# Twenty merge gate groups computed during the recurrence and kept in DRAM, one ring of PSUM banks, and an opening by quarters of the tokens

**Profiler page.** The page is one execution under the profiler, slowest core; times in us unless marked ns, Lnnn a source line. Parts: engine busy times, 40 slices in busy tenths (PEclk is TensorE's granted clock), DMA queues, the critical chain, the costliest instruction groups (busy, mean ns, idle before and its releaser), DMA issues.

```text
span 4363.3 us, 48224 instructions; the slowest of 8 cores (4342.4 to 4363.3 us)
## 1 busy us (share of the span) xinstructions
PE 3962.8 (91%) x19224; PEld 1777.3 (41%) x19224; DVE 2030.7 (47%) x1760; ACT 1585.5 (36%) x1451; POOL 265.1 (6%) x509
## 2 busy tenths in 40 slices
...
GB/s 170 38 62 37 104 108 90 108 127 159 95 34 53 69 38 82 104 110 128 154 71 43 56 74 25 93 115 117 146 130 50 52 44 75 22 107 83 70 117 85
DMA packets 125898, 376.02 MB, mean 86 GB/s; under 512 B 20976, under 2 KB 41456, under 8 KB 124656
## 3 DMA queue, kind: packets, MB, share of 16 engines
...
## 4 chain that ended last, share of the span: by engine, by line
PE 75%; ACT 9%; DVE 8%; issue 5%; DMA 2%; SPq 0%; DVEq 0%; ACTq 0%; POOL 0%; POOLq 0%
PE ps_all L523 25%; PE ps_all L549 14%; PE ps_all L478 10%; PE ps_all L500 5%; PE ps_all L383 4%; PE ps_all L412 4%; PE ps_all L469 3%; PE ps_all L396 3%; PE ps_all L490 2%; ACT L77 2%; DVE x L1107 2%; ACT rb L730 1%; ACT rb L810 1%; DVE rb L1040 1%; ACT h L691 1%
## 5 line engine op out<-in xcount | busy, mean ns | idle before, releaser
L523 PE MATMUL ps_all<-h,slot_o 128*128 128x512 bf16 x5376 | 1171.8, 379 | 6.8 <-DMA slot_o<-wi 4.8
L523 PEld LDWEIGHTS ps_all<-h,slot_o 128*128 128x128 bf16 x5376 | 522.4, 98 | 632.3 <-issue 11.1
L549 PE MATMUL ps_all<-uv,slot_d 128*128 128x512 bf16 x2048 | 462.9, 379 | 0.0
L1152 DVE TENSOR_TENSOR uv<-silu,ps_all 128x1024 bf16<-128x1024 f32 x128 | 156.3, 1221 | 638.8 <-PE ps_all L523 564.4
L478 PE MATMUL ps_all<-h,slot_a 128*128 128x512 bf16 x2048 | 452.4, 379 | 0.0
L780 ACT ACTIVATE silu<-ps_all 128x1024 f32<-128x1024 f32 x176 | 180.2, 1024 | 650.2 <-PE ps_all L523 634.4
L412 PE MATMUL ps_all<-conv,lru 128*128 128x512 bf16 x896 | 256.1, 430 | 91.1 <-ACT rb L730 91.1
L704 ACT ACTIVATE sq<-x 128x1024 f32<-128x1024 f32 x112 | 118.4, 1057 | 589.1 <-DVE x L1107 589.1
L730 ACT ACTIVATE rb<-ps_all,der 128x1024 f32<-128x1024 f32 x256 | 273.5, 1108 | 107.5 <-PE ps_all L412 99.9
L549 PEld LDWEIGHTS ps_all<-uv,slot_d 128*128 128x128 bf16 x2048 | 200.3, 98 | 241.7
L478 PEld LDWEIGHTS ps_all<-h,slot_a 128*128 128x128 bf16 x2048 | 199.8, 98 | 240.0
...
## 6 DMA issues: line engine op xcount, KB each, us to landing
...
```

The lines of the kernel that those rows point to most:

```text
L523: ins = pe.e.matmul(ps[qq], lhsT=K.slot2[s][:, w, k, :], rhs=K.hq(k, 2 * hf + qq), start=k == 0, stop=k == 7)
L549: ins = pe.e.matmul(ps[qq], lhsT=K.slotd[s][:, j, :], rhs=K.uvt(j)[:, qq * QW:(qq + 1) * QW], start=j == 0, stop=j == NJ - 1)
L1152: dve.e.tensor_tensor(out=halves(K.uvt(j)), in0=halves(K.silu[:]), in1=K.pair("uv", l, hf, j), op=ALU.mult).then_inc(K.vec.sem, K.vec.tick ...
```

**Starting point.**

| | us |
|---|---|
| median of 3 runs | 4363.04 (4360.76 to 4554.6) |
| the profiled execution | 4364.61 |
| its span, slowest core (core 5) | 4363.3 |
| the other cores' spans | 4342.4 to 4358.3 |
| PE busy in the span | 3962.8 (91%) |
| DVE busy | 2030.7 (47%) |
| ACT busy | 1585.5 (36%) |
| mean granted TensorE clock, core 5 | 0.964 |

**Task.**

```python
h = rmsnorm(x, norm1_g) * (1.0 + scale1) + shift1
z = h @ w_in + b_in                      # x_r 1024, y_r 1024, x_f 512, merge gates 2 x 1024
g = jax.nn.sigmoid(z[..., 2 * D_RNN + D_FNET:])
g_a = g[..., :D_MODEL]
g_b = g[..., D_MODEL:]
x_r = depthwise_conv(x_r, conv_w, conv_b)
rec, hf_last, hb_first = rglru_bidir(x_r, ...)   # two gates per direction, exp, sqrt, a scan forward and one backward
out_a = (rec * jax.nn.gelu(y_r)) @ w_lru_out
out_b = fourier_mix(x_f, on_grid) @ w_fnet_out
mixed = (g_a * out_a + g_b * out_b) @ w_out
x = x + gate1 * mixed
h2 = rmsnorm(x, norm2_g) * (1.0 + scale2) + shift2
uv = h2 @ ffn_w_in
x = x + gate2 * ((jax.nn.silu(uv[..., :D_FF]) * uv[..., D_FF:]) @ ffn_w_out)
```

**Patch.** Five of the eight tiles (m = 0 to 4), 20 groups of merge gates, are computed as fills inside the eight steps. ScalarE writes each tanh to one of two buffers, SyncE stores it in DRAM, and in the merge the pair for one tile and half is read back into one of four pairs of buffers that the recurrence has left. These gates' weights come through two small buffers; the merge's ring loads for tiles 0 to 4 are cut to the 8 blocks that are left. The merge goes in the order 0, 5, 1, 2, 6, 3, 4, 7, and two gate groups of tile 5 stand between the two kinds of product of tile 0. The bank pairs form one ring of four everywhere, the order within a step changes on all engines, and the gelu of a step is finished in that step. The first layer's first half of x is loaded, squared, summed and normed by quarters, and the second half's squares come after the first projections. The reload of x's first half for the residual waits for the last four reads of kept gates.

```diff
-ADA_MERGE = {0: [6], 1: [7], 2: [8], 3: [9, 10], 4: [11], 5: [12, 13], 6: [14], 7: [15]}
+MG = 5
+MERGE = [0, 5, 1, 2, 6, 3, 4, 7]
+KEPT = [(m_, w_, p_) for m_ in range(MG) for w_ in range(2) for p_ in range(2)]
+FRESH = [m_ for m_ in MERGE if m_ >= MG]
+
+
+ADA_MERGE = {5: [6, 7], 1: [8], 2: [9], 6: [10, 11], 3: [12], 4: [13], 7: [14, 15]}
 
 
 def ada_in_merge(l, m):
-    return ADA_MERGE[m] if l == 0 else []
+    return ADA_MERGE.get(m, []) if l == 0 else []
 
...
-    for m_ in range(8):
+    for m_ in MERGE:
         es.append(("merge", m_))
         es += [("ada", l_, b_) for b_ in ada_in_merge(l_, m_)]
     es += [("wout", p_, m_) for p_ in range(2) for m_ in range(4)]
...
-FILL_1 = {0: [("xf", 4)], 1: [("xf", 6)], 2: [("s1", 2), ("s1", 3)], 3: [("fold", 0), ("fold", 1)], 4: [("s2", 0, 0), ("s2", 0, 1)]}
-FILL_2 = {0: [("xf", 5)], 1: [("xf", 7)], 2: [("s1", 4), ("s1", 5)], 4: [("s2", 1, 0), ("s2", 1, 1)],
-          6: [("mg", 0, 0, 0), ("mg", 0, 0, 1)], 7: [("mg", 0, 1, 0), ("mg", 0, 1, 1)]}
-FILL_3 = {1: [("s1", 0), ("s1", 1)], 2: [("s1", 6), ("s1", 7)], 3: [("fold", 2), ("fold", 3)],
-          4: [("s2", g_, f_) for g_ in range(2, 4) for f_ in range(2)]}
+
+FILL_1 = {0: [("mg", 0)], 1: [("mg", 1)], 2: [("mg", 2)], 4: [("s2", 0, 0), ("s2", 0, 1)], 5: [("mg", 6)], 6: [("mg", 10)], 7: [("mg", 15)]}
+FILL_R = {6: [("mg", 11), ("mg", 12)], 7: [("mg", 16), ("mg", 17)]}
+FILL_2 = {0: [("xf", 4), ("xf", 5)], 1: [("xf", 6), ("xf", 7)], 2: [("s1", s_) for s_ in range(2, 6)], 3: [("fold", r_) for r_ in range(4)],
+          4: [("s2", g_, f_) for g_ in range(1, 3) for f_ in range(2)], 5: [("mg", 7)]}
+FILL_3 = {1: [("s1", 0), ("s1", 1)], 2: [("s1", 6), ("s1", 7), ("mg", 3)], 3: [("mg", 4), ("mg", 5)],
+          4: [("s2", 3, 0), ("s2", 3, 1)], 5: [("mg", 8), ("mg", 9)],
+          6: [("mg", 13), ("mg", 14)], 7: [("mg", 18), ("mg", 19)]}
 
 
 def on_act(f):
 
-    return f[0] == "mg" or (f[0] in ("s1", "fold") and f[1] % 2 == 0) or (f[0] == "s2" and f[2] == 0)
+    if f[0] == "s1":
+        return f[1] not in (3, 5)
+    if f[0] == "fold":
+        return f[1] % 2 == 0
+    return f[0] == "mg" or (f[0] == "s2" and f[1] in (0, 3))
+
+
+def in_step(i):
+
+    return FILL_1.get(i, []) + FILL_R.get(i, []) + FILL_2.get(i, []) + FILL_3.get(i, [])
+
+
+def gate_buffer(n):
+
+    return 0 if n < 2 else n % 2
 
...
+        self.gd = nc.dram_tensor("mg", [MG, 2, 2, 128, PW], F32, kind="Internal").ap()
...
+        self.sqh = [*self.sqb, *[at("sqb%d" % (2 + i), [128, PW], b_f + 8192 + 2048 * i, BF16) for i in range(4)]]
         self.accb = at("accb", [128, PW], b_n + 16384, BF16)
         self.ta = [self.r, self.acc]
         self.tb = [at("tb0", [128, PW], b_n + 4096), self.sq]
+        self.gst = [self.r, self.acc]
+        self.mgw = [at("mgw%d" % i, [128, 8, 128], b_n + (16384, 6144)[i], BF16) for i in range(2)]
...
+        self.kept = [[at("kept%d_%d" % (i, w), [128, PW], b_x0 + 8192 * (0, 2, 1, 3)[i] + 4096 * w) for w in range(2)] for i in range(4)]
...
-    turn = {"all": 0, "gate": 0, "fill": 0}
-
-    def take(ring, signal, *key):
-
-        members = {"all": (0, 1, 2, 3), "gate": (0, 1), "fill": (2, 3)}[ring]
-        p = members[turn[ring] % len(members)]
-        turn[ring] += 1
+    turn = [0]
+
+    def take(signal, *key):
+
+        p = turn[0] % 4
+        turn[0] += 1
         if p in free:
             pe.wait_ge(free[p][0], *free[p][1])
         free[p] = (signal, key)
@@ -341,25 +372,33 @@
...
 
-    def stat_first(pr):
-
-        ps = take("all", K.act, "ln", 0, 0, pr)
+    def stat_quarter(q):
+
+        ps = take(K.act, "ln0", q)
         for m in range(8):
-            pe.wait_ge(K.act, "sq0", pr, m)
+            pe.wait_ge(K.act, "sqq", q, m)
+            ins = pe.e.matmul(ps[0], lhsT=K.onesb[:], rhs=K.sqb[m % 2][:, 0:QW], start=m == 0, stop=m == 7)
+            ins.then_inc(K.mm.sem, K.mm.tick("sqq", q, m))
+
+    def stat_half():
+
+        ps = take(K.act, "ln", 0, 0, 1)
+        for m in range(8):
+            pe.wait_ge(K.act, "sqh", m)
             for qq in range(2):
-                ins = pe.e.matmul(ps[qq], lhsT=K.onesb[:], rhs=K.sqb[m % 2][:, qq * QW:(qq + 1) * QW], start=m == 0, stop=m == 7)
-            ins.then_inc(K.mm.sem, K.mm.tick("sq0", pr, m))
-        K.mm.also("stat", 0, 0, pr)
+                ins = pe.e.matmul(ps[qq], lhsT=K.onesb[:], rhs=K.sqh[m % 6][:, qq * QW:(qq + 1) * QW], start=m == 0, stop=m == 7)
+            ins.then_inc(K.mm.sem, K.mm.tick("sqh", m))
+        K.mm.also("stat", 0, 0, 1)
 
     def ada(l, b, w, landed, *key):
 
         pe.wait_ge(landed, *key)
-        ps = take("all", K.vec, "ada", l, b)
+        ps = take(K.vec, "ada", l, b)
         for i in range(3):
             for k in range(8):
                 ins = pe.e.matmul(ps[0][:, i:i + 1], lhsT=w[:, i * 8 + k, :], rhs=K.csb[:, k:k + 1], start=k == 0, stop=k == 7)
...
     def merge_gate(l, m, p, w):
         s = K.slot_of(l, "merge", m)
         pe.wait_ge(K.ld[s], l, "merge", m)
-        ps = take("all" if m > 0 else "fill", K.act, "mg", l, m, p, w)
+        ps = take(K.act, "mg", l, m, p, w)
         for qq in range(2):
             for k in range(8):
                 ins = pe.e.matmul(ps[qq], lhsT=K.slot3[s][:, 8 + 8 * w + k, :], rhs=K.hq(k, 2 * p + qq), start=k == 0, stop=k == 7)
         ins.then_inc(K.mm.sem, K.mm.tick("mg", l, m, p, w))
 
+    def kept_gate(l, n):
+
+        m, w, p = KEPT[n]
+        b = gate_buffer(n // 2)
+        pe.wait_ge(K.mgl[b], l, n // 2)
+        ps = take(K.act, "mg", l, m, p, w)
+        for qq in range(2):
+            for k in range(8):
+                ins = pe.e.matmul(ps[qq], lhsT=K.mgw[b][:, k, :], rhs=K.hq(k, 2 * p + qq), start=k == 0, stop=k == 7)
+        ins.then_inc(K.mm.sem, K.mm.tick("mg", l, m, p, w))
+
     def merge_b(l, m, p):
+        pe.wait_ge(K.ld[K.slot_of(l, "merge", m)], l, "merge", m)
         pe.wait_ge(K.act, "fold", l, 2)
         pe.wait_ge(K.vec, "fold", l, 3)
-        pe.wait_ge(K.act, "s2", l, 3, 0)
-        pe.wait_ge(K.vec, "s2", l, 3, 1)
-        ps = take("all", K.vec, "mb", l, m, p)
+        pe.wait_ge(K.vec, "s2", l, 2, 1)
+        pe.wait_ge(K.act, "s2", l, 3, 1)
+        ps = take(K.vec, "mb", l, m, p)
         for qq in range(2):
             q = 2 * p + qq
...
@@ -492,7 +543,7 @@
 
     def merge_a(l, m, p):
         s = K.slot_of(l, "merge", m)
-        ps = take("all", K.vec, "ma", l, m, p)
+        ps = take(K.vec, "ma", l, m, p)
         for qq in range(2):
             q = 2 * p + qq
             for k in range(8):
@@ -504,7 +555,7 @@
         s = K.slot_of(l, "wout", p, m // 2)
         pe.wait_ge(K.ld[s], l, "wout", p, m // 2)
         pe.wait_ge(K.vec, "mix", l, 7, p)
-        ps = take("all", K.vec, "res", l, 0, p, m)
+        ps = take(K.vec, "res", l, 0, p, m)
         for qq in range(2):
             q = 2 * p + qq
             for k in range(8):
...
 
...
+                for qq in range(2):
+                    raw(l, i + 2, w, qq)
+            else:
+                beside(l, FILL_R[i][w:w + 1])
+        for p in range(2):
+            gate(l, i, 1, 1, p)
         beside(l, FILL_2.get(i, []))
         if more:
             for p in range(2):
-                conv(l, i + 2, p, "fill")
-        beside(l, FILL_3.get(i, []))
-        if i > 0:
-            gelu(l, i, 0)
+                conv(l, i + 2, p)
+        if i == 4:
+            beside(l, FILL_3[4])
+        for p in range(2):
+            if (i, p) != (0, 0):
+                gelu(l, i, p)
+        if i != 4:
+            beside(l, FILL_3.get(i, []))
         if i + 1 < 8:
             for p in range(2):
                 gate(l, i + 1, 0, 0, p)
-        gelu(l, i, 1)
 
     pe.wait_ge(K.gp, "consts")
-    stat_first(0)
...
         if l == 0:
-            stat_first(1)
-        for c in range(2):
-            for qq in range(2):
-                raw(l, c, 0, qq, "all")
+            stat_quarter(1)
+        for qq in range(2):
+            for c in range(2):
+                raw(l, c, 0, qq)
         if l > 0:
             stat(l, 0, 1)
         for t in range(4):
             xf(l, t, 0)
             xf(l, t, 1)
-        gelu(l, 0, 0, "all")
-        for c in range(2):
-            for qq in range(2):
-                raw(l, c, 1, qq, "all")
+        if l == 0:
+            stat_half()
+        gelu(l, 0, 0)
+        for qq in range(2):
+            for c in range(2):
+                raw(l, c, 1, qq)
         for c in range(2):
             for p in range(2):
-                conv(l, c, p, "all")
+                conv(l, c, p)
         for p in range(2):
             gate(l, 0, 0, 0, p)
         for i in range(8):
             step(l, i)
-        for m in range(8):
-            if m == 0:
+        for m in MERGE:
+            if m == MERGE[0]:
                 for p in range(2):
                     merge_b(l, m, p)
+                for w in range(2):
+                    merge_gate(l, MERGE[1], 0, w)
                 for p in range(2):
```

(260 more changed lines are left out.)

68 lines of the change are left out of this document (28 added, 40 removed).

**After the run.** The edit saved 5.1% of the run time.

| | before | after |
|---|---|---|
| median, us | 4362.48 (4 runs) | 4144.73 (4 runs, 4129.62 to 4487.71) |
| ratio to before | | 0.9491, 95% interval 0.9432 to 0.9549 |
| slowest span of the profiled execution | 4363.3 | 4130.4 |
| PE busy, core 5 | 3962.8 | 3882.9 |
| PE idle, core 5 | 400.5 | 247.5 |

The kernel is 5.1% faster, some 222 us by the ratio. In some executions of most kernels here the cores of one die or of both were granted a lower clock (4487.71 us above, up to 4998.27 us for the kernel before), so ratios and stages are compared only between executions and cores where that was not so. Of the 232.9 us between the two spans, 153 are less idle time of TensorE and 80 are less busy time for the same 19224 matmuls, that is, a higher granted clock (0.979 in the mean instead of 0.964).

What follows compares the result with a forecast made beforehand. No engine was taken as full in the steps, while TensorE fills the merge. The terms gave 4363 - 226 - 20 - 10 = 4107, say 4110 us, 8 times in 10 between 4055 and 4190.

Steps and rivals of the forecast that it cites:

- the moved groups, 226 us: Merge to steps: sixteen groups of 3.53 us per layer fit 69 us of TensorE idle, saving 226 us over four layers.
- order, ring and clock, 20 us: Steps: a possible full clock, set against groups not fitting holes and stores holding the ring, leaves 20 us gain.
- the opening, 10 us gained: Opening: starting on a quarter of the tokens gives about 10 us, estimated from TensorE's 67.8 us wait for squares.
- The path to no gain: Steps: ScalarE, awaiting a gate's store, holds the ring; each group adds 3.53 us; near 4353 us; within 2% had 0.05.

**Why the total was right and three of its terms were not.**

**The main cause.** The kernel became 5.1% faster because the new order within the steps and the single ring of bank pairs took TensorE's waits out of the recurrence steps, which also raised the granted clock, and because moving matmul groups into the steps then paid. Six kernels separate the three. (A group is 16 matmuls, one tile of one merge gate for one half of the tokens; the steps held four groups per layer before and hold twenty after.) First all four layers, us, as the mean of cores 0 to 3; steps and merges are taken from the first start of their matmuls:

| order in the step | bank rings in the steps | gate groups in the steps of a layer | steps | merges | sum | whole core |
|---|---|---|---|---|---|---|
| old | two | 4 | 1175.6 | 782.0 | 1957.6 | 4352.2 |
| old | two | 20 | 1385.7 | 562.8 | 1948.4 | 4356.3 |
| new | two | 4 | 1106.9 | 778.4 | 1885.3 | 4301.3 |
| new | two | 20 | 1287.1 | 529.2 | 1816.2 | 4221.5 |
| new | one | 4 | 990.2 | 808.1 | 1798.4 | 4208.8 |
| new | one | 20 | 1149.4 | 560.7 | 1710.0 | 4115.8 |

Then the second layer of core 1, with TensorE's idle time in the steps and the clock granted in them:

| order | rings | groups | steps | PE idle | clock | merge | sum |
|---|---|---|---|---|---|---|---|
| old | two | 4 | 295.7 | 55.5 | 0.90 | 194.6 | 490.3 |
| old | two | 20 | 340.7 | 50.6 | 0.93 | 143.4 | 484.1 |
| new | two | 4 | 274.9 | 45.1 | 0.93 | 196.9 | 471.8 |
| new | two | 20 | 319.9 | 38.4 | 0.95 | 130.1 | 450.0 |
| new | one | 4 | 248.6 | 28.7 | 0.97 | 198.6 | 447.2 |
| new | one | 20 | 288.5 | 17.6 | 0.98 | 138.0 | 426.5 |

The first row of each is the kernel before, the last the changed kernel; all but the first have the new opening. In the steps and merges, with four groups in the steps, the new order gives 72.3 us and the single ring 86.9; the sixteen groups then give 88.4. That is 247.6 us, and the opening takes 10.8 of them back on these cores. In the old order with two rings the same sixteen groups gave 9.2 us in the steps and merges, less than the new opening lost: the slowest core took 4389.33 us against 4365 to 4366 of the kernel before. In the new order with two rings they gave 69.1, so the order makes most of the difference and the single ring the rest. (The places of the groups in the step differ between the two orders as well.)

**What the prediction said of the moved groups, 226 us.** It took 16 groups of 3.53 us per layer out of a merge that TensorE fills, and let them vanish in 69 us of idle per layer. The first half held: the merges became 215 us shorter on the slowest core. The second half was wrong: idle time is not room. The 69 us were read in a stretch that starts 15 us before the steps and ends 53 us behind them; in the steps themselves TensorE was idle for 55, less than the 56.5 us of the groups. And with the groups moved alone, it stayed idle for 50.6 us in the second layer's steps where it had been for 55.5, and over the four layers a group lengthened the steps by 3.3 us. Of that idle time the largest single part stood before the recurrence gates, where the program order puts TensorE in front of a bank that ScalarE still has to empty, and it hardly changed. In the second layer of core 1, before and with the groups moved alone:

```profile
PE ps_all L412 <- ACT rb L730: 22.8, 12, 3.8
PE ps_all L450 <- ACT rb L803: 20.1, 9, 3.8
```

The rest is many small waits, most of them of the Fourier work or right behind it, none over 4.1 us. That a group put elsewhere in the step leaves a wait as it is fits these numbers; it wasn't tested wait by wait. In the new order a group cost 2.8 us of its 3.53 with two rings and 2.5 with one.

**What it said of order, ring and clock, 20 us.** This term was mis-sized: 159 us in the steps and merges. In the second layer the steps became 47.1 us shorter at equal work. Of these, 26.8 are idle time and 20.3 are the clock: the same 1030 matmuls took 240.19 us busy at a granted clock of 0.90 and 219.86 at 0.97. The prediction had written the clock's price down (0.286 us per gate matmul in the steps, 0.221 elsewhere) and then set it against losses that it only guessed. Its first term was 138 us too large (226 instead of 88) and its second 139 us too small (20 instead of 159), so that 4110 us came near the measured 4145 by luck.

The clock went with the waits: as TensorE's idle time in the second layer's steps falls from 55.5 to 17.6 us, from kernel to kernel, the granted clock rises from 0.90 to 0.98 (second table). The recurrence gates show it on core 1, before and after:

```profile
L412 PE MATMUL ps_all<-conv,lru 128*128 128x512 bf16 x896 | 253.5, 426 | 91.0 <-ACT rb L730 91.0
L451 PE MATMUL ps_all<-conv,lru 128*128 128x512 bf16 x896 | 215.5, 385 | 0.0
```

The Trainium skill, page "TensorE: Matmul & The Clock Gate", section "A second HAM failure mode: psum-queue depth-cycling", tells of this pattern: a matmul stream that cycles through PSUM banks idles briefly between groups, the clock steps down and up again, and the loss is in throughput while the median matmul still reads 379 ns. The trace agrees: the median of these 896 matmuls is 379 ns before and after, while their mean fell from 426 to 385 ns and their busy time from 253.5 to 215.5 us.

**What it said of the opening, 10 us gained.** It came out with the other sign: the first recurrence gate started at 143.5 us instead of 129.5 on the slowest core, and at 139.9 instead of 129.1 in the mean of cores 0 to 3. The part that the prediction looked at worked, as the first projections started at 70.5 us instead of 87.6. But the projections behind then waited 3.6 us for normed tokens, 6.2 us for the Fourier weights and 11.1 us for gelu weights, whose load was queued behind the squares of the second half, and these squares now come last. From the first projections to the first gate the granted clock was 0.84 in the mean, and 1.00 with the opening of before. With the opening of before put back into the changed kernel, the first gate was back at 129.3 us. That kernel took 4120 to 4123 us, but its ratio (0.9441) lies within the interval of the changed kernel's (0.9432 to 0.9549), so a gain in the whole time isn't shown. With only the gelu weights loaded earlier, the 11.1 us wait turned into one of 6.7 us for the second half's norm, the wait for the Fourier weights grew from 6.2 to 11.4 us, and the first gate came no earlier. The prediction priced the wait that the change removes and not those it uncovers.

**The path to no gain** that it named, each group lengthening the steps by its own time, is nearly what happened when the groups were moved alone (3.3 us of 3.53 a group). The cause that it gave, ScalarE waiting for a gate's store, has a part in it: on core 1 ScalarE waited 33.7 us over that kernel for such stores, against 11.2 in the changed kernel. But TensorE's idle time in the steps was there in the kernel before, which stores no gates, and of the 210 us by which the steps grew these waits are the smaller part.

**Left open.** In the old order only one placement of the groups was tried, and it is the one with the 33.7 us of waits for stores: a part of the 60 us between what the groups gave there and in the new order may be this placement. A single ring in the old order wasn't tried, so how much of its 86.9 us needs the new order isn't known. The changed kernel waits about 7 us per layer for the second Fourier tables, which the kernel before didn't. These loads share their queue with the stores of the gates, but that can't be all: the wait is missing with twenty groups in the old order, and with four in the new one, and is there in every kernel with both.
